# Scores of both heads as 64-row tiles into two banks, key norms moved into the exponential's scale

## The edit

The queries are scaled once, by the product of both norm weights, and the keys are copied unscaled. A score matmul runs over the 64 rows of its head; the two heads' matmuls alternate and go to banks 4 and 5, and a pair of packs is treated every second step. GpSimd squares the keys; TensorE sums them with the squares as the stationary operand, one matmul of 2 columns for each block of 128 keys, so that a key's sum lies on its own partition, as its scores do. ScalarE turns them into reciprocal norms, which are the scale of the exponential; so there is one exponential for each block of keys. Bank 3 takes all sums of squares, the projections have banks 0 to 2. The query's sum of squares comes after the next projection instead of inside it, its scaling one step later, the mask and the value matmuls one step later. Keys are projected ahead of queries.

```diff
-ITEMS = [(kind, 0, r) for r in range(4) for kind in "qkv"]
-ITEMS += [(kind, g, 0) for g in (1, 2) for kind in "qkv"]
+ITEMS = [(kind, 0, r) for r in range(4) for kind in "kqv"]
+ITEMS += [(kind, g, 0) for g in (1, 2) for kind in "kqv"]
 ITEMS += [("z", 0, r) for r in range(4)]
-ITEMS += [(kind, g, r) for r in (1, 2, 3) for g in (1, 2) for kind in "qkv"]
+ITEMS += [(kind, g, r) for r in (1, 2, 3) for g in (1, 2) for kind in "kqv"]
...
+PAIRS = []
+for _p in range(8):
+    PAIRS.append((0, None, [(kb, 256 if kb < 15 else 128, 256 * (kb % 2)) for kb in (2 * _p, 2 * _p + 1)]))
 for _r in range(4):
-    for _h in range(2):
-        PACKS.append((_h, 1, _r, [(4 * _r, 256, 0), (4 * _r + 1, 256, 256)]))
-        PACKS.append((_h, 1, _r, [(4 * _r + 2, 256, 0), (4 * _r + 3, 128, 256)]))
-        PACKS.append((_h, 2, _r, [(4 * _r + j, 128, 128 * j) for j in range(4)]))
-NP = len(PACKS)
-NP0 = 16
+    PAIRS.append((1, _r, [(4 * _r, 256, 0), (4 * _r + 1, 256, 256)]))
+    PAIRS.append((1, _r, [(4 * _r + 2, 256, 0), (4 * _r + 3, 128, 256)]))
+    PAIRS.append((2, _r, [(4 * _r + j, 128, 128 * j) for j in range(4)]))
...
+KNORMS = [(0, 3)] + [(g, r) for r in range(4) for g in (1, 2)]
+NK = len(KNORMS)
...
-    q0 = [ar.alloc([S], BF16) for _ in range(2)]
+    q0 = ar.alloc([S], BF16)
     k0 = ar.alloc([S], BF16)
+    sqk0 = ar.alloc([S], BF16)
+    sqkr = [ar.alloc([512], BF16) for _ in range(2)]
...
-            n = 24 * hp + QK_BEFORE[it]
+            n = 12 * hp + Q_BEFORE[it]
             e.wait_ge(sem["sq"], n + 1)
-            take(4, "ln_q", n + 1)
-            e.matmul(banks[4][:, :], lhsT=bdones, rhs=sqt[n % 2][:, :], start=True, stop=True).then_inc(sem["nrm_mm"], 1)
-
-        def has_norm(t):
+            take(3, "ln_q", n + 1)
+            e.matmul(banks[3][:, :], lhsT=bdones, rhs=sqt[n % 2][:, :], start=True, stop=True).then_inc(sem["nrm_mm"], 1)
+
+        def key_norms(t):
+
+            hp, it = divmod(t, NI)
+            _, g, r = ITEMS[it]
+            n = NK * hp + KNORMS.index((g, r))
+            e.wait_ge(sem["ksq"], 12 * hp + K_BEFORE[it] + 1)
+            take(3, "ln_k", n + 1)
+            src, nblk = (sqk0, 16) if g == 0 else (sqkr[(n - hp - 1) % 2], 4)
+            for blk in range(nblk):
+                mm = e.matmul(banks[3][:, 2 * blk:2 * blk + 2], lhsT=src[:, 128 * blk:128 * blk + 128],
+                              rhs=bdones[:, 0:128:64], start=True, stop=True)
+            mm.then_inc(sem["kn_mm"], 1)
...
-            b = it % 4
+            b = t % 3
...
-                    if blk == 2 and has_norm(t - 1):
-                        norm_sum(t - 1)
...
+        def scores(hp, p):
+
+            g, r, jobs = PAIRS[p]
+            if p == 0:
+                e.wait_ge(sem["q_scaled"], 12 * hp + 4)
+                e.wait_ge(sem["k_kept"], 12 * hp + 4)
+            elif p >= NPAIR0:
+                e.wait_ge(sem["q_scaled"], 12 * hp + Q_BEFORE[ITEMS.index(("q", g, r))] + 1)
+                e.wait_ge(sem["k_kept"], 12 * hp + K_BEFORE[ITEMS.index(("k", g, r))] + 1)
+            for h in range(2):
+                take(4 + h, "pexp", NP * hp + 2 * p + h + 1)
+            for i, (kb, ncol, off) in enumerate(jobs):
                 if g == 0:
-                    keys, queries, o = k0, q0[h], kb * 128
+                    keys, queries, o = k0, q0, kb * 128
                 else:
                     n = (4 * hp + r) % NREG
...
+                    keys, queries, o = kr[g][:, n, :], qr[g][:, n, :], (kb % 4) * 128
+                for h in range(2):
+                    lo = 64 * h
+                    mm = e.matmul(banks[4 + h][:, off:off + ncol], lhsT=keys[lo:lo + 64, o:o + 128],
+                                  rhs=queries[lo:lo + 64, o:o + ncol], start=True, stop=True)
+                    if i == len(jobs) - 1:
+                        mm.then_inc(sem["s_mm"], 1)
...
+        def values(hp, p):
+            g, r, jobs = PAIRS[p]
+            for h in range(2):
+                bank = banks[6 + h]
+                n = NU * hp + 2 * (p - NPAIR0) + h
+                e.wait_ge(sem["pmask"], NP * hp + 2 * p + h + 1)
...
-            if pack_at(t - LAG):
-                scores(*pack_at(t - LAG))
-            at = pack_at(t - LAG - 2)
-            if at and at[1] >= NP0:
+            if is_kind(t - 1, "q"):
+                norm_sum(t - 1)
+            if is_kind(t - 3, "k") and ITEMS[(t - 3) % NI][1:] in KNORMS:
+                key_norms(t - 3)
+            if pair_at(t - LAG):
+                scores(*pair_at(t - LAG))
+            at = pair_at(t - LAG - 3)
+            if at and at[1] >= NPAIR0:
...
+        def key_rstd(hp, it):
+
+            _, g, r = ITEMS[it]
+            n = NK * hp + KNORMS.index((g, r))
+            e.wait_ge(sem["kn_mm"], n + 1)
+            nk = 32 if g == 0 else 8
+            dst = rk0[:, :, :] if g == 0 else rkr[g, (4 * hp + r) % NREG]
+            e.activation(out=lnk[:, n % 2, 0:nk], in_=banks[3][:, 0:nk], func=AF.Ln,
+                         scale=1.0 / 64, bias=epsb[:, 0:1]).then_inc(sem["ln_k"], 1)
+            e.wait_ge(sem["ln_k"], n + 1)
+            e.activation(out=dst.rearrange("p b h -> p (b h)"), in_=lnk[:, n % 2, 0:nk], func=AF.Exp,
+                         scale=-0.5).then_inc(sem["rk"], 1)
+
         def square(t, hp, it):
-            n = 24 * hp + QK_BEFORE[it]
+            n = 12 * hp + Q_BEFORE[it]
             e.wait_ge(sem["item_mm"], t + 1)
             if n >= 2:
                 e.wait_ge(sem["nrm_mm"], n - 1)
-            e.activation(out=sqt[n % 2][:, :], in_=banks[it % 4][:, :], func=AF.Square).then_inc(sem["sq"], 1)
+            e.activation(out=sqt[n % 2][:, :], in_=banks[t % 3][:, :], func=AF.Square).then_inc(sem["sq"], 1)
 
         def gate(t, hp, r):
             e.wait_ge(sem["item_mm"], t + 1)
             if hp > 0 and r == 0:
                 e.wait_ge(sem["uT"], 8 * hp)
...
+            e.activation(out=sz1[:, r * 512:(r + 1) * 512], in_=banks[t % 3][:, :], func=AF.Silu).then_inc(sem["sz1"], 1)
+
...
+        def exp_scores(hp, p):
+
+            g, r, jobs = PAIRS[p]
+            if p == 0 or p >= NPAIR0:
+                e.wait_ge(sem["rk"], NK * hp + (0 if g == 0 else KNORMS.index((g, r))) + 1)
+            for h in range(2):
+                e.wait_ge(sem["s_mm"], NP * hp + 2 * p + h + 1)
+                if g == 0:
+                    dst = P0[h][:, p * 512:]
+                    if hp > 0 and p == 0:
+                        e.wait_ge(sem["pv_mm"], NU * (hp - 1) + 19 + h)
+                else:
+                    n = NU * hp + 2 * (p - NPAIR0) + h
+                    dst = PT[n % 4]
+                    if n >= 4:
+                        e.wait_ge(sem["pv_mm"], n - 3)
+                for i, (kb, ncol, off) in enumerate(jobs):
+                    rk = rk0[:, kb, h:h + 1] if g == 0 else rkr[g, (4 * hp + r) % NREG][:, kb % 4, h:h + 1]
+                    a = e.activation(out=dst[:, off:off + ncol], in_=banks[4 + h][:, off:off + ncol], func=AF.Exp, scale=rk)
+                    if i == len(jobs) - 1:
+                        a.then_inc(sem["pexp"], 1)
...
-            at = pack_at(t - LAG - 3)
-            if at and PACKS[at[1]][1] == 2:
+            at = pair_at(t - LAG - 4)
+            if at and PAIRS[at[1]][0] == 2:
                 denominators(*at)
+            at = item_at(t)
+            if at and ITEMS[at[1]][0] == "q":
+                square(t, *at)
             at = item_at(t - 1)
-            if at and ITEMS[at[1]][0] in "qk":
+            if at and ITEMS[at[1]][0] == "q":
                 rstd(*at)
-            at = item_at(t)
-            if at:
-                hp, it = at
-                kind, g, r = ITEMS[it]
-                if kind in "qk":
-                    square(t, hp, it)
+            at = item_at(t - 3)
+            if at and ITEMS[at[1]][0] == "k" and ITEMS[at[1]][1:] in KNORMS:
+                key_rstd(*at)
             if 0 <= t - LAST_TURN < 4:
                 hT_evict(3, 2 * (t - LAST_TURN))
-            if pack_at(t - LAG):
-                exp_scores(*pack_at(t - LAG))
+            if pair_at(t - LAG):
+                exp_scores(*pair_at(t - LAG))
...
-        e.tensor_scalar(out=gq8[:, :], in0=vecs[:, V_QG:V_QG + 6], scalar1=0.125, scalar2=None,
-                        op0=ALU.mult).then_inc(sem["gq8"], 1)
+        e.scalar_tensor_tensor(out=gq8[:, :], in0=vecs[:, V_QG:V_QG + 3], scalar=0.125, in1=vecs[:, V_KG:V_KG + 3],
+                               op0=ALU.mult, op1=ALU.mult).then_inc(sem["gq8"], 1)
...
+        def scale(t, hp, it):
+            _, g, r = ITEMS[it]
+            n = 12 * hp + Q_BEFORE[it]
+            e.wait_ge(sem["rstd_q"], n + 1)
+            scores_done(g, hp, r)
+            e.scalar_tensor_tensor(out=place(g, q0, qr, hp, r), in0=in_order(g, banks[t % 3][:, :]),
+                                   scalar=gq8[:, g:g + 1], in1=in_order(g, sdt[n % 2][:, :]),
+                                   op0=ALU.mult, op1=ALU.mult).then_inc(sem["q_scaled"], 1)
```

(152 more changed lines are left out.)

94 lines of the change are left out of this document (26 added, 68 removed).

## What the kernel has to compute

```python
h = rms_norm(x, norm_g[layer]) * (1.0 + scale) + shift
proj = h @ w_in                                   # q, k, v of 3 groups, and z
q = rms_norm(qkv[:, :, g, 0], q_norm[g])          # over the 64 of a head
k = rms_norm(qkv[:, :, g, 1], k_norm[g])
s = einsum("nbqhd,nbkhd->nhbqk", qb, kb) * (Dh ** -0.5)
s = where(valid, s - slopes * dist, NEG_INF)      # causal band
o, lse = softmax over the keys, times v           # per group
o = sum(softmax(lse over the groups) * o)
x = x + gate * ((o * silu(z)) @ w_out)
```

## The kernel as it stood

| what | value |
|---|---|
| time, median of 3 runs | 1298.94 us (1298.17 to 1299.66) |
| profiled execution, span of its slowest core | 1301.9 us (cores 1289.0 to 1301.9) |
| its mean granted TensorE clock by core | 0.967 to 0.983; 1.00 from 600 to 1140 us |
| busy: PE, DVE, ACT, POOL | 1150.7, 812.5, 794.9, 160.6 us |
| share of PE in the chain that ended last | 71% |
| L786 and L789, ScalarE, logarithm and exponential of the norms, x192 each | 687 and 631 ns |
| L796, ScalarE, square of a projection, x192 | 588 ns |
| L1086, L1089, L1091, VectorE, scaling of keys and queries, x96 each | 878, 882, 880 ns |
| L1105, VectorE, copy of a projection bank to bf16, 128x512, in the window 740 to 1140 us | 682 ns |
| L1238, GpSimd, multiplication over 3072 columns of bf16 | 5304 ns |

### One profiled run, no edit

One profiled execution on the slowest core, in us unless ns is written; L12 is line 12 of the kernel. 1 busy time (PEld: TensorE's weight loads), 2 busy tenths in 40 slices (PEclk: granted clock), 3 DMA queues, 4 the chain that ended last, 5 costly groups with the idle time before them and its releaser, 6 DMA issues.

```text
span 1301.9 us, 27537 instructions; the slowest of 8 cores (1289.0 to 1301.9 us)
## 1 busy us (share of the span) xinstructions
PE 1150.7 (88%) x9024; PEld 679.8 (52%) x9024; DVE 812.5 (62%) x1374; ACT 794.9 (61%) x1327; POOL 160.6 (12%) x192
## 2 busy tenths in 40 slices
PE   0389998579978989989989989989989999998898
PEld 0335554234434556556556556556556555655554
DVE  3435666358886647656656656656656765665676
ACT  4132222335465678877877887887887877777710
POOL 3312434010224100000000000000000000000000
PEclk9589999779999999999999999999999999999899
DMA  9926898685203703203113022022221220320524
GB/s 232 200 43 121 174 196 159 147 148 94 33 1 53 111 10 58 46 10 54 33 26 54 11 48 46 18 50 26 38 50 17 43 52 6 56 34 10 147 98 162
DMA packets 73063, 94.80 MB, mean 73 GB/s; under 512 B 37952, under 2 KB 46944, under 8 KB 72928
## 3 DMA queue, kind: packets, MB, share of 16 engines
q0 software_dynamic: 22032, 48.87, 24.3%
q1 hardware_dynamic: 34384, 39.98, 10.4%
q10 hardware_dynamic: 16512, 4.19, 1.5%
HBM read 121.42 MB, written 20.46 MB: 109 GB/s over the span
## 4 chain that ended last, share of the span: by engine, by line
PE 71%; ACT 9%; DMA 8%; issue 7%; DVE 2%; SPq 1%; POOL 1%; ACTq 0%; DVEq 0%; POOLq 0%
PE bank L568 30%; PE bank L449 7%; PE bank L555 6%; PE bank L596 5%; PE bank L534 4%; PE bank L619 4%; PE bank L627 4%; DMA xs<-x 3%; PE bank L499 2%; PE bank L486 2%; PE bank L614 2%; DMA arena<-ada_w 2%; ACT arena L796 2%; ACT arena L786 1%; ACT L817 1%
## 5 line engine op out<-in xcount | busy, mean ns | idle before, releaser
L568 PE MATMUL bank<-hT,arena 128*128 128x512 bf16 x2048 | 505.9, 380 | 0.0
L568 PEld LDWEIGHTS bank<-hT,arena 128*128 128x128 bf16 x2048 | 199.8, 100 | 181.1 <-issue 0.2
L817 ACT ACTIVATE arena<-bank 128x512 bf16<-128x512 f32 (+1 forms) x320 | 179.5, 561 | 32.7 <-PE bank L596 32.5
L786 ACT ACTIVATE arena<-bank,epsb 128x512 f32<-128x512 f32 x192 | 131.9, 687 | 107.7 <-PE bank L534 107.7
L1089 DVE SCALAR_TENSOR_TENSOR arena<-bank,gq,arena 128x512 bf16<-128x512 f32 x96 | 84.7, 882 | 147.9 <-ACT arena L789 147.9
L596 PE MATMUL bank<-arena 128*128 128x256 bf16 (+1 forms) x768 | 119.2, 251 | 20.6 <-ACT arena L817 20.6
L555 PE MATMUL bank<-arena,hT 128*128 128x128 bf16 x2048 | 135.1, 219 | 0.0
L789 ACT ACTIVATE arena<-arena 128x512 f32<-128x512 f32 x192 | 121.2, 631 | 17.6
L555 PEld LDWEIGHTS bank<-arena,hT 128*128 128x128 bf16 x2048 | 125.2, 106 | 8.0
L796 ACT ACTIVATE arena<-bank 128x512 bf16<-128x512 f32 x192 | 112.8, 588 | 19.4 <-PE bank L568 18.0
L1086 DVE SCALAR_TENSOR_TENSOR arena<-bank,vecs_s,arena 128x512 bf16<-128x512 f32 x96 | 84.3, 878 | 64.7 <-ACT arena L789 61.6
(11 more groups left out here) (104 smaller groups left out, 1418.3 us busy)
## 6 DMA issues: line engine op xcount, KB each, us to landing
arena<-w POOLq DMA_DIRECT2D x80, 256.0 KB, 4.9
arena<-ada_w POOLq DMA_DIRECT2D x24, 512.0 KB, 8.5
xs<-x SPq DMA_DIRECT2D x16, 512.0 KB, 18.4
y<-xs SPq DMA_DIRECT2D x16, 512.0 KB, 2.7
arena<-w POOLq DMA_DIRECT2D x8, 512.0 KB, 13.0
conv_in<-arena SPq DMA_DIRECT2D x32, 128.0 KB, 6.7
arena<-conv_in SPq DMA_DIRECT2D x8, 512.0 KB, 6.0
conv_out<-arena SPq DMA_DIRECT2D x32, 128.0 KB, 7.1
```

The costliest lines, as they stand in the source:

```text
L568: mm = e.matmul(banks[b][:, :], lhsT=w[:, dc, :], rhs=hT[:, dc, r * 512:(r + 1) * 512], start=(dc == 0), stop=(dc == 7))
L786: e.activation(out=sdt[n % 2][:, :], in_=banks[4][:, :], func=AF.Ln, scale=1.0 / 64, bias=epsb[:, 0:1]).then_inc(sem["ln_q"], 1)
L817: e.activation(out=dst, in_=banks[5][:, 0:tot], func=AF.Exp).then_inc(sem["pexp"], 1)
```

## Forecast, written ahead of the run

TensorE was taken to set the attention stage's pace; per head pair 2.0 us (scores), 0.5 us (sums of squares) and 2.5 us (waits) make 5.0 us, 40 us over eight pairs: 1259 us, range 1236 to 1294.

## On the chip

Slower: a run takes 2.1% more time than it did.

The changed kernel is slower: the ratio of its time to that of the kernel before is 1.0212 (95% interval 1.0184 to 1.0239). The spans of its cores are 1310.5 to 1327.6 us.

The account below looks back on a forecast made before the run.

Parts of the forecast that it names:

- The sum: TensorE, per head pair: gains of 2.0 us (scores), 0.5 us (sums of squares) and 2.5 us (waits), 5.0 us in all.
- the sentence on the other side: Way to a slower kernel: side-by-side gain lost, denominators delay query norms, banks run dry; 3 us more a pair, 1323 us; slower 0.14.
- The clock: TensorE in the attention stage: taken as busy for 94.8 of 100 us at the full clock.
- Waits at the scores and sums: TensorE's idle time before scores and sums of squares: 2.5 of 5.2 us a head pair come back.
- The scores' 2.0 us a head pair: Score matmuls on TensorE: side-by-side heads save up to 4.6 us, less small packs and 40 row changes; 2.0 us net.
- Sums of squares: TensorE, per head pair: 12 matmuls of 0.248 us go, 48 of two columns come at some 0.05 us; 0.5 us net.
- ScalarE: Must not take over: falls from 79 to about 70 us; 96 shorter exponentials take 30 us instead of 22.

## Review

### Why the prediction was wrong

The forecast was 1259 us, 1236 to 1294; the kernel took 1324 to 1329 us. The step that failed isn't a term of the sum at all: that the projections, which had waited for nothing, would go on waiting for nothing with three banks instead of four. The sum put it at nothing. It stood only in the sentence on the other side, which had two parts: the gain of the score matmuls is eaten by the changes between 64 and 128 rows, and four denominator operations on ScalarE hold up the query norms until the banks run dry, 1323 us. The first part came out. Of the second, the banks did run dry, but for other operations, mostly the gates: of the eight waits at the projections in a head pair only one, of 0.30 us, stands behind the denominators (they delay a query's square, and so its sum and its scaling). That 1323 us is near the measured time is partly luck.

**The main cause: the ring of three projection banks.** Bank 3 was given to the sums of squares, so a projection's bank is wanted again three steps later instead of four. What reads the banks was left with its old lag or a longer one. The gates of two z banks stood behind 1.57 us of exponentials and a 1.28 us table load, the query's scaling behind a sum of squares moved behind the next projection. The projections waited 31.5 us in 400 us of the attention stage, 8.3 us for each head pair, where the kernel before has no such wait; a head pair became 3.1 us longer (101.8 to 104.9 us), so the waits ate a gain and more. The kernel before with only its fourth projection bank taken away took 1324.5 us, ratio 1.0195, as slow as the changed kernel. The changed kernel with the gates ahead of the exponentials, nothing else moved, took 1280.2 us; with the query's sum and scaling a step earlier alone, 1306.2 us; with both, 1261.4 us, ratio 0.9676. VectorE, which does the scaling, wasn't what made it late: it stood idle before 43 of its 45 scalings in the 400 us, 41 times for ScalarE's query norm.

**The clock.** The forecast reckoned at the full clock. In the changed kernel TensorE stood for 3.17 us in front of a projection, and that projection's eight matmuls took 3.29 us instead of 1.89; the granted clock was at the lower of its two levels, 1.2 GHz, and its mean was 0.76 from 672 to 679 us. This happened in each head pair and puts about 1.5 us on top of the wait. With the gates first the longest wait of a projection is 0.8 us and the clock stays at 1.00. By the Trainium skill, TensorE: Matmul & The Clock Gate, What's actually happening, the clock gate follows how busy the engine has been recently; by that rule, the trace agrees, as the half clock came with the longest wait of each head pair. Where no wait was longer than 1.2 us (the kernel before, also with its fourth bank taken away, and the changed kernel with the gates first, alone or with the early sum) the clock stayed at full from 740 to 1140 us.

**Waits at the scores and sums: right, and too small.** Two score banks and a later sum of squares were to bring 2.5 us of 5.2 us a head pair back; in the changed kernel these waits went from 20.5 us in 400 us to 1.7 us, by the profile's idle time before an instruction. This gain was real, and was more than paid back at the projections. It is also larger than the idle time says: by the start times in the trace of the kernel before, a sum of squares starts 0.14 us late on average behind a 512-column projection matmul (16 a head pair) and 0.39 us late inside the 128-column ones (8 a head pair), 5.4 us a head pair where it has 3.2, since the ends of matmuls are modelled. With the gates first and the query's sum early it is 0.6 us.

**The scores' 2.0 us a head pair: not there.** The two heads' matmuls do run side by side, but going over to 64 rows and back costs as much as it saves. In the kernel before, the timeline has

```profile
564.74 0.38 PE L596 MATMUL bank<-arena 128*128 128x256 bf16 x2
564.96 1.46 PE L568 MATMUL bank<-hT,arena 128*128 128x512 bf16 x6
```

so two matmuls of 256 columns, one head, keep the engine for 0.22 us, and two heads for 0.44 us. In the changed kernel

```profile
663.76 0.59 PE L595 MATMUL bank<-hT,arena 128*128 128x512 bf16 x2
664.29 0.39 PE L627 MATMUL bank<-arena 64*128 64x256 bf16 x4
664.62 0.40 PE L605 MATMUL bank<-cstb,arena 128*128 128x128 bf16 x4
```

the four matmuls of both heads keep it for 0.33 us, and start at 664.29, though two matmuls of 0.216 us from 663.76 end their turn at 664.19: 0.10 us to go over to 64 rows. 0.33 + 0.10 = 0.43 us, against 0.44. All 20 pairs of packs of a head pair, reckoned in this way, take 8.2 us before and 8.1 to 8.2 us after; the packs of 256 and 128 columns are even a little slower (0.37 us for both heads, against 0.33). By the Trainium skill, TensorEngine Tiling (Array Packing), Key Properties, changing the tiling mode drains the engine; the trace agrees, with about 0.1 us at each of the two changes of a pair. The forecast's price was also too high: its 0.248 us for a projection matmul is busy time by count, which takes in the tail of every burst, and by the start times they come 0.216 us apart, so that halving the scores could save 4.1 us at most and not 4.6.

**Sums of squares: right in kind, and too small.** Forecast 0.5 us a head pair, with 50 ns for each matmul of two columns; by the trace they start 27 ns apart, so 12 x 0.216 - 48 x 0.027 = 1.3 us.

**ScalarE: the conclusion right, the size of an exponential wrong.** The smaller exponentials were reckoned from the plain ones of 512 and 384 columns (589 and 475 ns), at 360 ns for 256 columns and 250 for 128. They took 478 and 379, 0.12 us more each. They read their scale from memory, one value per partition; by the Trainium skill, ScalarE: Activation LUTs, What ACT_TABLE_LOAD costs, each such operand adds about 93 ns, and the trace agrees roughly. In a row they overlap, so the exponentials of a head pair keep ScalarE busy for 34 us where 30 were forecast. Its whole busy time from 740 to 1140 us fell from 79 to 71 us in each 100, near the forecast 70, but the head pair is longer now: for each it fell from 80 to 75 us. It still isn't the limit: with a single exponential for each pack (the key norms left out of the scores) the changed kernel took 1307.2 us, ratio 1.0068, with the same two waits at the projections.

**The sum.** The start times of TensorE's matmuls, over six head pairs of each trace, give the whole account for a head pair of the changed kernel: projections late by 9.2 us, half clock 1.6 us, against 6.8 us of waits gone in front of sums and scores and 1.3 us of matmuls gone from the sums of squares; the scores 0, the value matmuls 0.4 us more. That is 3.1 us longer, as measured. With both late readers moved the kernel takes 1261.4 us, near the forecast 1259, but for other reasons: of its gain of 5.5 us a head pair (101.8 to 96.3) 5.9 us is waiting that went away in front of sums and scores and 1.3 us the cheaper sums, less 1.0 us that the projections still wait and 0.7 us at the value matmuls; nothing of it is the faster score matmuls. (These terms are read with each head's score matmuls in a row, which took the same time, 1259.6 us.)

What stays open: the score tiling undone with all else kept wasn't tried, so that it gains nothing rests on the start times alone; and the changed kernel with a fourth projection bank wasn't tried either, so that the ring costs it what it costs the kernel before is shown only from the other side, by the late readers moved.

### What to carry to other kernels

Before a buffer is taken from a ring, list everything that frees it, with what stands ahead of it on its engine, and compare with the steps that are left: a ring with no waits in the profile has a slack that the profile doesn't show, and it can be under one step. Where a late reader is found, its place in the engine's program is cheaper to change than the ring; two reorderings turned 2.1% slower into 3.2% faster. Small packs of 64-row matmuls between 128-row ones gain only what is left after two changes of the tiling; here the two cost 0.2 us, as much as the tiling saves.

### What the hardware showed beyond what was expected

- Matmuls on different halves of the rows start 3 to 7 ns apart (13 ns in packs of four 128-column blocks, where all matmuls of one head stand ahead of the other's), also when a later one stands behind another of the first half in the program: it starts ahead of that one, which started at 120 ns.
- A change between 128-row and 64-row matmuls costs about 0.1 us each way.
- Matmuls of 2 columns with a new 128x128 stationary operand each come 27 ns apart.
- VectorE's mask multiplications are slow where they overlap one of GpSimd's squares of the keys (1043 ns for 512 columns). In the attention stage of the changed kernel, 143 of those over 128x512 with the mask repeated twice overlapped none and took 420 ns on average, as in the kernel before (423); the 31 that overlapped one took 815 ns, up to 1301. The means of all from 740 to 1140 us, 487 ns with the mask repeated twice and 738 with it repeated four times, mix the two kinds. VectorE had room, and no wait of TensorE names them.
